# Filler projections of a hybrid decoder layer: one projection job moved from the prompt top-k stage to the sample attention stage

### Which function is being tuned?

```python
logits = einsum('bqhd,bld->bqhl', iq, keys_i) * IDX_DIM ** -0.5
score = einsum('bqh,bqhl->bql', iw, relu(logits))      # indexer
score = where(admissible, score, MASK_VALUE)
top_score, idx = top_k(score, topk)                     # 128 keys for prompt, 256 for sample
s = q . k_sel ; p = softmax(s) ; o = p . v_sel
```

### What was edited?

The share of the prompt stage ends with c2 in place of r3, and the weights at the three top-k points are 18, 25 and 34 in place of 35, 44 and 53. SP's load loop in this stage ends one job earlier. Since the next share begins where the last ended, the sample stage's share (which ends with dt, as before, with its weights unchanged) now begins with r3. No product is added or removed.

```diff
             for i in range(NT):
-                weights += [1] * 8 + [(1, 35, 44, 53)[i]] + [1] * 18
-            share = Share("r3", weights)
+                weights += [1] * 8 + [(1, 18, 25, 34)[i]] + [1] * 18
+            share = Share("c2", weights)
             with nc.Block() as block:
                 @block.sync
                 def _(sp):
-                    stream(sp, J["r3"] + 3, l)
+                    stream(sp, J["c2"] + 3, l)
```

### What does the profiler show before the change?

How to read it: one execution, slowest core, us unless ns; L and a number is a source line. 1 busy time by engine, 2 the same in 40 slices (tenths; PEclk the granted TensorE clock), 3 DMA queues, 4 the chain that set the end, 5 groups by cost and what they waited for, 6 DMA issues and landing times. The chain is left out here.

```text
span 3705.2 us, 45255 instructions
## 1 busy us (share of the span) xinstructions
PE 3389.1 (91%) x18070; PEld 2392.7 (65%) x18070; DVE 1756.2 (47%) x3303; ACT 750.4 (20%) x1584; POOL 261.9 (7%) x266
## 2 busy tenths in 40 slices
PE   5999899999888889999989998998998988999998
PEld 2644555577667767888846445455766676778887
DVE  2145487134544555455412563950445364554543
ACT  1122323112322211000012233231223231110000
POOL 0000321200100010000000004112000001000000
PEclk9999999989999999999989999997999999999999
DMA  3221255532314122222232114546341321322221
GB/s 125 72 83 70 81 181 184 173 117 103 110 42 135 41 95 69 91 69 74 74 98 97 56 58 150 169 133 212 98 132 58 101 69 36 118 69 91 78 73 67
DMA packets 274973, 366.11 MB, mean 99 GB/s; under 512 B 39262, under 2 KB 171230, under 8 KB 274628
## 3 DMA queue, kind: packets, MB, share of 16 engines
q1 hardware_dynamic: 232348, 260.85, 21.4%
q0 software_dynamic: 21504, 75.51, 6.2%
q10 hardware_dynamic: 20904, 26.78, 2.0%
HBM read 312.76 MB, written 50.34 MB: 98 GB/s over the span
## 5 line engine op out<-in xcount | busy, mean ns | idle before, releaser
L378 PE MATMUL ps<-hT,ring 128*128 128x272 f32 x3072 | 779.8, 408 | 59.8 <-PEq L155 32.3
L378 PEld LDWEIGHTS ps<-hT,ring 128*128 128x128 f32 x3072 | 589.4, 197 | 207.0 <-issue 56.9
L372 PE MATMUL ps<-ring,hT 128*128 128x512 f32 (+3 forms) x1600 | 644.1, 542 | 33.0 <-DVE hT L625 18.4
L372 PEld LDWEIGHTS ps<-ring,hT 128*128 128x128 f32 (+1 forms) x1600 | 273.2, 195 | 314.6 <-issue 292.9
L378 PE MATMUL ps<-branchT,ring 128*128 128x272 f32 x1024 | 266.9, 415 | 38.7 <-DVE arena L488 23.8
L2511 PE MATMUL ps<-hT,ring 128*128 128x272 f32 x1136 | 279.1, 396 | 17.4 <-DVE hT L2636 17.4
L378 PEld LDWEIGHTS ps<-branchT,ring 128*128 128x128 f32 x1024 | 198.8, 199 | 97.7 <-DVE arena L488 29.6
L2511 PEld LDWEIGHTS ps<-hT,ring 128*128 128x128 f32 x1136 | 217.9, 192 | 63.6 <-issue 18.2
L2511 PE MATMUL ps<-arena,ring 128*128 128x272 f32 x720 | 178.1, 402 | 13.4 <-PEq L155 10.6
L2511 PEld LDWEIGHTS ps<-arena,ring 128*128 128x128 f32 x720 | 140.0, 195 | 44.6 <-issue 11.4
L949 DVE MAX8 branchT<-arena 32x8 f32<-32x2080 f32 x64 | 148.2, 2316 | 2.2
(11 more groups left out here) (482 smaller groups left out, 4418.8 us busy)
## 6 DMA issues: line engine op xcount, KB each, us to landing
ring<-in_w_in SPq DMA_DIRECT2D x44, 2048.0 KB, 8.3
ring<-in_w_gu SPq DMA_DIRECT2D x44, 1024.0 KB, 6.5
spill<-stage ACTq DMA_DIRECT2D x72, 256.0 KB
arena<-spill SPq DMA_DIRECT2D x16, 1024.0 KB, 5.6
ring<-in_w_branch SPq DMA_DIRECT2D x16, 1024.0 KB, 5.2
ring<-in_w_down SPq DMA_DIRECT2D x8, 1536.0 KB, 6.7
ring<-in_w_down SPq DMA_DIRECT2D x8, 1280.0 KB, 5.8
ring<-in_w_out SPq DMA_DIRECT2D x4, 2048.0 KB, 9.4
```

The lines of the kernel that those rows point to most:

```text
L372: mm = pe.matmul(bank[0:m, 0:w], hT[:, c, t0:t0 + m], slot3(j)[:, c, 0:w], start=(c == 0), stop=(c == kn - 1))
L378: mm = pe.matmul(bank[:, 0:HALF], slot3(j)[:, c, at:at + P], src, start=(c == 0), stop=(c == kn - 1))
```

### What were the times without the change?

| | |
|---|---|
| median of 3 runs | 3722.19 us (3706.96 to 3725.55) |
| profiled execution, device time | 3706.96 us |
| its span, first to last instruction | 3705.2 us |
| PE busy | 3389.1 us (91%) |
| DVE busy | 1756.2 us (47%) |
| ACT busy | 750.4 us (20%) |
| mean granted TensorE clock | 0.957 |

### Did it help?

Slower: a run takes 1.7% more time than it did.

The changed kernel takes 3784.26 us, the median of 4 runs (3776.77 to 3788.73). The kernel before takes 3720.77 in the same comparison (3706.96 to 3725.55). The ratio is 1.0174, with an interval of 1.016 to 1.0188: slower by 64 us. I had forecast 3766, in a range of 3738 to 3796.

The account below looks back on a forecast made before the run. PE's own instruction list was taken as the bound. Per layer, 31.9 + 7.8 - 3.1 - 0.9 - 8.0 - 2.8 = +24.9 us, +50 for two layers, giving 3757 or 3772 by base; forecast 3766, range 3738 to 3796.

Parts of the forecast that it names:

- likeliest case: Whole kernel: the author's own forecast, chance 0.66, slower by +35 to +72 us, 3742 to 3794.
- Step 2: Prompt top-ks: filler leaves, only DVE's lateness of 3.1 us a layer returns; PE idles 8.1, 6.6 and 7.3 us.
- step 3: Indexer parts and attention heads of the prompt stage: less PE work, saving 0.9 and 8.0 us a layer.
- step 4: Tile 3 and prompt stage's end: ACT no longer swaps Exp and Silu tables, saving 2.8 us a layer.
- step 5: Behind the three new prompt idle times: PE's clock halves, costing 2.6 us each, +7.8 us a layer (0 to 13.8).
- step 1: Sample stage: takes r3's 40 products with PE the bound on both sides of the top-k, +31.9 us a layer.
- rival C: Attention heads of tiles 1 to 3: clock stays low, +32 us a layer for 7.8; 3805 and 3820; chance 0.04.
- Rival B: Prompt idle times: the clock doesn't fall, or not so as to matter; 3741 and 3756; chance 0.13.
- Rival D: First part of sample stage: bound by gathers beside c3's load, adding 5 to 9 us, 3767 to 3790; chance 0.07.

Follow-up runs that it names:

- experiment 10: Kernel before with the narrow dt products (8 columns) moved between xbc0 and xbc1 in the sample stage: 3723.92 us, ratio 1.0004.
- experiment 11: Kernel before with the narrow dt products put ahead of both xbc0 and xbc1, so they run among the cached keys: 3718.15 us, ratio 1.0014.
- experiment 8: Changed kernel with only the first and last of the eight products of each r3 tile run, output incomplete: 3752.21 us, ratio 1.009.
- experiment 9: Kernel before with one extra useless 512-column product at each of the 32 cached-key blocks of the sample stage: 3744.64 us, ratio 1.0101.
- experiment 1: Changed kernel with 9, 8 and 7 useless identity products filling PE's pauses under the three prompt top-ks: 3767.74 us, ratio 1.0135.
- experiment 5: Changed kernel with weights 11 and 19 for 1 and 18: tile 1's heads get only wide products, tile 2's begin with strips: 3811.34 us, ratio 1.0254.
- experiment 3: Changed kernel with the old top-k weights 35, 44 and 53, so only the share's end moves: 3778.04 us, ratio 1.0154.
- experiment 2: Changed kernel with 9, 8 and 7 useless products under the prompt top-ks, both operands data of hT: 3761.37 us, ratio 1.0105.
- experiment 6: Changed kernel with weights 11 and 19 for 1 and 18, plus 12, 9 and 7 useless products under the prompt top-ks: 3786.19 us, ratio 1.0158.
- experiment 12: Kernel before with r3's strip tile first and weights 1, 37, 48 and 68, so no attention heads hold strips: 3716.5 us, ratio 1.0002.
- experiment 7: Changed kernel with weights 11, 19, 38 and 20, so the heads of tiles 1 and 2 hold wide products only: 3806.85 us, ratio 1.0251.

### Why was the prediction right, and where it was not?

The direction held, and the time fell into the range, 12 us below its upper end. The same sum said +50; the medians gave +64, and the profiled pair +80.7, which is above the +35 to +72 of the likeliest case. Part of the 80.7 is luck of the pair: the profiled execution of before had no half clock in tiles 1 to 3, where layer 1 of the same prompt stage had 28.7 us of it in experiment 10 and 10.2 in experiment 11. By layer, each step's forecast beside what the profiled pair shows; the half clock is taken at 0.42 us each and the row above it is what is left of the prompt stage's change:

| | forecast | layer 1 | layer 2 |
|---|---|---|---|
| steps 2 to 4, prompt stage without the clock | -14.8 | -9.2 | -9.8 |
| step 5, half clock | +7.8 | +16.7 | +13.0 |
| step 1, sample stage | +31.9 | +34.7 | +33.0 |
| ahead of retention | 0 | +2.3 | 0 |
| sum | +24.9 | +44.4 | +36.3 |

(The parts are rounded; tile 0 and rounding make up 0.1 us in each layer. I have no cause for the 2.3 us ahead of retention.)

Step 1 was right in size and in place. DVE's wait at line 1259 was to be about 42 us and is 45.41; the stage was to grow by 30 to 33 and grew by 33 to 35. Its reason, PE as the bound on both sides of the top-k, was put too strongly. The indexer-key phase stands on a floor, most likely that of the gathers (experiment 8), and the cached-key stretch, which I had read as having no holes, has 10 us of them that filler without an emptying can use (experiment 9). For r3 the two didn't help. Some 3 us of the growth are clock: the cached-key stretch takes 198.0 us with 6.8 us at half clock and 194.6 without (experiment 1).

Step 2 was right: the pauses were to be 8.1, 6.6 and 7.3 us and are 9.37, 8.51 and 7.25, released by Exp, and DVE's first bias waits no more. Pauses 1 and 2 are each longer by 1.3 to 1.9 us than worked out.

Steps 3 and 4 together gave less than said: steps 2 to 4 brought 9.2 and 9.8 us in place of 14.8. Tile 1 with its clock at 1.00 (experiment 1) is 2.3 us shorter than before, where step 3 counted five of its thirteen strips there, some 3 us, beside the work in the indexer heads. At the stage's end the 1.3 us of step 4 came (5.3 to 3.9). In tile 3 none of its 1.5 us can be seen: at full clock the tile would take an estimated 68.7 us (75.1 less 15.3 x 0.42), against 67.8 before.

Step 5 failed, and it is the main miss: 16.7 and 13.0 us where I had 7.8, so more than the upper end of 13.8 in layer 1. The mechanism (clock 0.50 behind each pause) was right. Two sizes were wrong. The first is the 5 us of work at half clock for each pause: behind the three, PE works 17.0, 7.5 and 8.5 us at half clock in layer 1, and 16.0, 3.5 and 8.1 in layer 2. The second is a fall for which the sum had no term: 6.8 and 3.4 us at the start of tile 3, behind a wait of 1.27 us.

The 17 us stand in tile 1, where strips come right behind the pause; in tile 2 wide products come first. I had counted the strips only as shorter. Strips behind a pause can keep the clock at 1.2 GHz for long: 17 us in tile 1 of after, 31 in experiment 5, 42 in experiment 3. They need not: with the same instructions it was 3.4 us in the other layer of experiment 3 (tile 2, against 34.1). That is rival C's mechanism, in one tile of three, and step 5 came to about half of C's price (16.7 and 13.0 against 32 us a layer). I had dismissed C because tile 3 of before had 8 strips in its heads at clock 1.00. Experiment 10 shows that this row was one course of two.

So what failed in step 5 is the use of one profiled execution as a bound. "The clock was 1.00 here" shows that it can hold, and not that it must.

The Trainium skill says that a loop which lets PE wait between bursts pays the throttled restart each time, at half of the throttled time (TensorE: Matmul & The Clock Gate, HAM oscillation). The trace agrees on the restarts, all three of them in both layers. On the price the measurement decides: 0.42 us for each us in these mixed heads.

Rival B fell: the clock did fall. Rival D wasn't seen as a stall of its own; the indexer-key phase grew by 14.5 us against the 13.7 of work put into it.

**What stays open.** Why the clock falls behind a pause of 1 to 2.8 us in one pass and holds in another of the same program (experiments 1, 2, 6, 10, 11 and 12). It fell with strips behind the pause and without any (tile 1 in experiment 6, experiment 12). Why strips sometimes draw the stretch out to 30 or 40 us and at other times don't is open too: no run tells the two courses apart. Whether it is the strips as such, or that heads with strips hold less PE work in all, wasn't tested either.

### What carries over to other kernels?

Filler between dependent steps has two jobs, to use PE's time and to keep its clock up; where all filler in the heads was wide, no stretch at half clock behind a top-k's pause was over 12.1 us, so narrow products are better placed where PE waits anyway. That alone gained nothing in total, though (experiments 7 and 12). Work that leaves a stage where another engine sets the pace gives only that engine's lateness back, and costs its full length where PE is the bound, so look for the DVE wait that PE ends: its size (31.83 us here) says how far the cover is from being reached. Before a clock of 1.00 in one trace is used as a bound, compare the same stretch in the other layer and in other executions.

### What did the runs show of the hardware?

- PE can be busy 28.98 of 29 us and stay at clock 0.50, when strip products (128 columns, weights 32 wide) stand between short products (experiment 5). With 8-column products the mean was 0.66 over 30 us, behind pauses of under 1 us (experiment 11).
- With wide products behind it, a pause of 12.92 us was followed by 7.2 and 11.6 us at half clock in the two layers, one of 8.78 by 7.6 and 6.5, one of 2.77 by 10.2. Within these, the length of the pause didn't set that of the recovery.
- Without strips in the heads no stretch behind a top-k's pause was longer than 12.1 us (34 passes). With strips, 17 of 50 lasted 13.6 to 44.8 us and the rest under 9.
- One us of PE work at half clock cost 0.42 us of time in the attention heads.
- Behind a pause of 0.98 us, 25 us ran at half clock in one execution and none in another of the same instructions: 11 us of spread from one event.
